# Both narrow projections with high and low weights side by side in one stationary tile, and the first projection unit worked token tile by token tile

**Profiler page.** One profiled execution on the slowest core, in us unless ns is written; L12 is line 12 of the kernel. 1 busy time (PEld: TensorE's weight loads), 2 busy tenths in 40 slices (PEclk: granted clock), 3 DMA queues, 4 the chain that ended last, 5 costly groups with the idle time before them and its releaser, 6 DMA issues.

```text
span 1375.2 us, 18090 instructions
## 1 busy us (share of the span) xinstructions
PE 1339.8 (97%) x6451; PEld 1052.0 (76%) x6451; DVE 701.6 (51%) x1294; ACT 552.2 (40%) x1001; POOL 229.5 (17%) x232
## 2 busy tenths in 40 slices
PE   8999999999999999999999989997999999999998
PEld 7777688888888888888777854445888888888887
DVE  4459887543443333233888678765444334333222
ACT  5336665433333322222463456664433332332221
POOL 2057571221111111011000001011211111110010
PEclk9999999999999999999999999999999999999999
DMA  7322222333333333332244200000333333343221
GB/s 227 92 62 62 62 62 66 92 91 103 92 93 105 92 109 107 103 93 74 85 126 120 77 16 1 1 2 1 92 92 92 103 95 92 102 119 105 86 62 61
DMA packets 203944, 114.11 MB, mean 83 GB/s; under 512 B 5712, under 2 KB 200528, under 8 KB 203760
## 3 DMA queue, kind: packets, MB, share of 16 engines
q1 hardware_dynamic: 203264, 112.97, 28.0%
q0 software_dynamic: 416, 0.35, 0.3%
q10 hardware_dynamic: 208, 0.06, 0.0%
HBM read 111.27 MB, written 2.10 MB: 82 GB/s over the span
## 4 chain that ended last, share of the span: by engine, by line
PE 85%; DVE 6%; ACT 4%; issue 3%; POOL 2%; DMA 0%; DVEq 0%; POOLq 0%; SPq 0%; ACTq 0%
PE acc L591 24%; PE acc L592 24%; PE acc L593 24%; PE acc L1074 2%; PE aux L1061 2%; PE acc L1021 1%; PE aux L1021 1%; DVE w_low L498 1%; ACT score L1471 1%; ACT w_high L479 1%; PE acc L1003 1%; PE acc L679 0%; PE aux L713 0%; PE aux L591 0%; PE acc L1084 0%
## 5 line engine op out<-in xcount | busy, mean ns | idle before, releaser
L498 DVE TENSOR_TENSOR w_low<-raw,w_high 128x1024 fp32r<-128x1024 f32 (+1 forms) x187 | 247.6, 1324 | 519.4 <-ACT w_high L479 519.2
L591 PE MATMUL acc<-y_high,w_high 128*128 128x512 f32 x992 | 391.9, 395 | 2.5 <-DVE w_low L490 2.0
L593 PE MATMUL acc<-y_high,w_low 128*128 128x512 f32 x992 | 386.6, 390 | 0.0
L592 PE MATMUL acc<-y_low,w_high 128*128 128x512 f32 x992 | 386.2, 389 | 0.0
L479 ACT ACTIVATE w_high<-raw 128x1024 fp32r<-128x1024 f32 (+1 forms) x187 | 206.8, 1106 | 329.2 <-PE acc L593 322.2
L591 PEld LDWEIGHTS acc<-y_high,w_high 128*128 128x128 f32 x992 | 185.8, 187 | 43.2 <-DVE w_low L490 3.4
L593 PEld LDWEIGHTS acc<-y_high,w_low 128*128 128x128 f32 x992 | 185.7, 187 | 39.9
L592 PEld LDWEIGHTS acc<-y_low,w_high 128*128 128x128 f32 x992 | 185.9, 187 | 38.8 <-issue 0.7
L591 PE MATMUL acc<-ffn_high,w_high 128*128 128x512 f32 (+1 forms) x374 | 141.0, 377 | 0.0
L592 PE MATMUL acc<-ffn_low,w_high 128*128 128x512 f32 (+1 forms) x374 | 140.8, 377 | 0.0
L593 PE MATMUL acc<-ffn_high,w_low 128*128 128x512 f32 (+1 forms) x374 | 140.8, 377 | 0.0
(11 more groups left out here) (308 smaller groups left out, 1681.7 us busy)
## 6 DMA issues: line engine op xcount, KB each, us to landing
raw<-in_l_w_in_dram SPq DMA_DIRECT2D x44, 512.0 KB, 3.7
raw<-in_l_w_gate_dram SPq DMA_DIRECT2D x44, 512.0 KB, 3.7
raw<-in_l_w_up_dram SPq DMA_DIRECT2D x44, 512.0 KB, 3.7
raw<-in_l_w_down_dram SPq DMA_DIRECT2D x32, 704.0 KB, 4.5
raw<-in_l_w_out_dram SPq DMA_DIRECT2D x16, 512.0 KB, 3.5
x_rows<-in_x_dram SPq DMA_DIRECT2D x4, 512.0 KB, 5.0
raw<-in_l_cmp_w_k_dram SPq DMA_DIRECT2D x4, 512.0 KB, 3.7
raw<-in_l_cmp_w_v_dram SPq DMA_DIRECT2D x4, 512.0 KB, 3.6
```

The costliest lines, as they stand in the source:

```text
L498: dve.tensor_tensor(dst, src, high.bitcast(F32), ALU.subtract).then_inc(S("split_low"), 1)
L591: pe.matmul(o, ah, bh, start=first, stop=False)
L592: pe.matmul(o, ah, bl, start=False, stop=False)
L593: return pe.matmul(o, al, bh, start=False, stop=last)
```

**Old kernel.**

| what | value |
|---|---|
| median of 3 runs | 1374.83 us (1374.56 to 1377.83) |
| profiled execution | 1377.12 us, span 1375.2 us |
| TensorE (PE) busy | 1339.8 us, 97% of the span |
| weight loads (PEld) busy | 1052.0 us, 76% |
| VectorE (DVE) busy | 701.6 us, 51% |
| ScalarE (ACT) busy | 552.2 us, 40% |
| chain that ended last | PE 85%, DVE 6%, ACT 4%, issue 3%, POOL 2% |
| granted TensorE clock, mean | 0.995 |

**Computes.**

```python
def mlstm_diff_mixer(y, pos, layer_idx, w_in, ...):
    qk_m, v_m, o_m, i_pre, f_pre, q_d, k_d, v_d = split_cols(y @ w_in, EVEN_SPLITS)
    ...
    log_i = (i_pre + b_igate).astype(jnp.float32).transpose(0, 2, 1)
    log_f = jax.nn.log_sigmoid((f_pre + b_fgate).astype(jnp.float32)).transpose(0, 2, 1)
    h_m = mlstm_chunkwise(heads(q_m), heads(k_m), heads(v_m), log_i, log_f)
    ...

def nsa_mixer(y, pos, w_in, ..., b_gate, w_out):
    q, k_c, v_c, k_s, v_s, k_w, v_w, gate_pre = split_cols(y @ w_in, ODD_SPLITS)
    ...
    gates = jax.nn.sigmoid(gate_pre.reshape(B, S, NSA_HEADS, 3) + b_gate).reshape(B, S, G, HPG, 3)
    ...

# the trunk: y = rmsnorm(x, l0_mix_norm); h = x + mlstm_diff_mixer(y, ...); h = h + swiglu_ffn(h, ...)
#            y = rmsnorm(h, l1_mix_norm); h = h + nsa_mixer(y, ...);        h = h + swiglu_ffn(h, ...)
```

**Modification.** The narrow units IF and GT put the high part of the weights in columns 0 to 63 of a stationary tile and the low part in columns 64 to 127. One matmul with `yh` then gives high by high in the first 64 rows of PSUM and low by high in the other 64, and a second one adds high by `yl` to the first 64: 2 matmuls for a slice of features, in place of 3. The two halves are added afterwards: for IF by VectorE (products into `gsum` and `godd`, then two sums), for GT behind the turn into tokens (two additions, not one). The sums for lambda move from behind VM 0 to behind VM 1.

At the start the load of unit 0 goes between the first and the other three tiles of x; the first gain gets a semaphore and a turn of its own; x goes through PSUM banks 6 and 7; and unit VD 0 is worked in four pieces, each as soon as its token tile is turned and split. The 10 matmuls on constants ahead of VD 0 go; 4 stand ahead of the first tile of x and 2 behind it.

```diff
         elif kind == "IF":
             b = 6
+        elif kind == "X":
+            b = 6 + k % 2
...
+        def narrow_parts(u, part):
+            tiles = wh[u % SPL][:, 0:KT * P].rearrange("p (k n) -> p k n", n=P)[:, :, 64 * part:64 * part + 64]
+            if u == FIRST["IF"]:
+                return tiles.rearrange("p k (g h) -> p k g h", h=32)[:, :, :, 0:4]
+            return tiles[:, :, 0:48]
...
-            for u in range(RAW):
+            load_rows(0)
+            load_unit(0)
+            for i in range(1, TT):
+                load_rows(i)
+            for u in range(1, RAW):
                 load_unit(u)
...
                 for k in range(KT):
-                    mm = mm3(ps(tile)[0:n, :], wh[s][:, k * n:(k + 1) * n], wl[s][:, k * n:(k + 1) * n],
-                             yh[:, tcol(k)], yl[:, tcol(k)], k == 0, k == KT - 1)
+                    both, high = wh[s][:, col(k)], wh[s][:, k * P:k * P + 64]
+                    if k:
+                        pe.matmul(ps(tile)[0:64, :], high, yl[:, tcol(k)], start=False, stop=False)
+                    mm = pe.matmul(ps(tile)[:, :], both, yh[:, tcol(k)], start=(k == 0), stop=(k == KT - 1))
+                    if k == 0:
+                        pe.matmul(ps(tile)[0:64, :], high, yl[:, tcol(k)], start=False, stop=False)
...
+            def first_tokens(i):
+                tile = ("VD", i)
+                wait_bank(pe, tile)
+                for k in range(2):
+                    if i == 0 and k == 0:
+                        pe.wait_ge(S("first_low"), 1)
+                    elif i == 0:
+                        unit_split(0)
+                    if i < TT - 1:
+                        pe.wait_ge(S("y_tile_low"), 2 * i + k + 1)
+                    else:
+                        pe.wait_ge(S("y_low"), k + 1)
+                    y = slice(k * T + i * P, k * T + (i + 1) * P)
+                    mm = mm3(ps(tile)[:, :], yh[:, y], yl[:, y], wh[0][:, tcol(k)], wl[0][:, tcol(k)], k == 0, False)
+                if i == TT - 1:
+                    mm.then_inc(S("unit_done"), 1)
...
-            for w in range(10):
-                pe.matmul(aux[:, 0, 0:256], ident, kc[:, 0:256], start=True, stop=True)
-            for j in range(4):
+            warm(4)
+            rows_in(0)
+            pe.transpose(aux[:, 1, 0:8], prow[0:8, 0:P], ident[0:8, 0:8]).then_inc(S("gain_turned"), 1)
+            warm(2)
+            rows_in(1)
+            first_tokens(0)
+            rows_in(2)
+            first_tokens(1)
+            rows_in(3)
+            first_tokens(2)
...
+            first_tokens(3)
+            for j in range(1, 4):
                 token_unit(AT["VD", j], [("VD", i) for i in range(4)], j, True)
...
-                        mm = pe.transpose(aux[:, 2, 48 * i:48 * i + 48], gpre[:, col(i)], ident[0:48, 0:48])
+                        mm = pe.transpose(aux[:, 2, col(i)], gpre[:, col(i)], ident)
...
+            rows_taken(0)
+            act.activation(wh[0][:, 0:T], raw[0][:, 0:T], ACT.Copy).then_inc(S("first_high"), 1)
+            act.activation(wh[0][:, T:2 * T], raw[0][:, T:2 * T], ACT.Copy).then_inc(S("split_high"), 1)
+            act.wait_ge(S("first_gain"), 1)
+            first_y(0)
+            for i in range(1, 3):
+                rows_taken(i)
+                first_y(i)
+            split_high(act, 1)
+            rows_taken(3)
+            first_y(3)
...
+                    dve.tensor_tensor(gsum, ps(("IF", 0))[0:64, :], rinv[0:64, :], ALU.mult)
+                    dve.tensor_tensor(godd, ps(("IF", 0))[64:128, :], rinv[64:128, :], ALU.mult)\
...
+                    dve.scalar_tensor_tensor(out=fpre, in0=gsum[32:36, :], scalar=bif[32:36, 1:2], in1=godd[32:36, :],
+                                             op0=ALU.add, op1=ALU.add).then_inc(S("f_pre"), 1)
+                    dve.tensor_tensor(ipre, gsum[0:4, :], godd[0:4, :], ALU.add).then_inc(S("i_pre"), 1)
...
+                        dve.tensor_tensor(g3, sides[:, :, 0, :], bgate.unsqueeze(1).to_broadcast([P, TT, 48]),
+                                          ALU.add).then_inc(S("gates_high"), 1)
+                        dve.wait_ge(S("gates_high"), 1)
+                        dve.tensor_tensor(g3, g3, sides[:, :, 1, :], ALU.add).then_inc(S("gates_added"), 1)
```

More of the change, by code:

```diff
@@ L98 @@
 HALVED = [u + 1 for u, (name, _) in enumerate(UNIT_LIST) if name in ("C1K", "C1V") and UNIT_LIST[u + 1][0] != "VSW"]
+NARROW = [FIRST[name] for name in ("IF", "GT")]
 WIDTH = {"IF": KT * 8, "GT": KT * 48, "DN0": UNIT, "DN1": UNIT}
@@ L347, in trunk @@
         ipre, fpre = row("i_pre", 41, 1)[0:4, :], row("f_pre", 42, 1)[0:4, :]
+        gsum, godd = row("gate_sums", 43, 1)[0:64, :], row("gate_odd", 40, 1)[0:64, :]
         Gh = row("ffn_high", 0, HT, F32R)
@@ L352, in trunk @@
         qraw = row("q_raw", 0, 8)
-        gpre = row("gate_pre", 31, 1)[0:48, :]
+        gpre = row("gate_pre", 31, 1)
         selm = row("sel_mask", 0, 4)
@@ L453, in load, with narrow_raw @@
             eng.dma_start(view, src).then_inc(S(f"raw_in{u % RAW}"), 16)
-        def if_columns(w):
-            return w[:, 0:KT * 64].rearrange("p (k g h) -> p k g h", g=2, h=32)[:, :, :, 0:4]
+        def narrow_parts(u, part):
[3 more added lines that the diff above has]
+            return tiles[:, :, 0:48]
+        def narrow_raw(u):
+            flat = raw[u % RAW]
+            if u == FIRST["IF"]:
+                return flat[:, 0:KT * 8].rearrange("p (k g h) -> p k g h", g=2, h=4)
+            return flat[:, 0:KT * 48].rearrange("p (k n) -> p k n", n=48)
         def split_high(act, u, it=0, per=0):
@@ L476, in split_high @@
             dst, src = wh[u % SPL][:, 0:w], raw[u % RAW][:, 0:w]
-            if u == FIRST["IF"]:
-                dst, src = if_columns(wh[u % SPL]), src.rearrange("p (k g h) -> p k g h", g=2, h=4)
+            if u in NARROW:
+                dst, src = narrow_parts(u, 0), narrow_raw(u)
             act.activation(dst, src, ACT.Copy).then_inc(S("split_high"), 1)
@@ L494, in split_low @@
             dst, src, high = wl[u % SPL][:, 0:w], raw[u % RAW][:, 0:w], wh[u % SPL][:, 0:w]
-            if u == FIRST["IF"]:
-                dst, high = if_columns(wl[u % SPL]), if_columns(wh[u % SPL])
-                src = src.rearrange("p (k g h) -> p k g h", g=2, h=4)
+            if u in NARROW:
+                dst, src, high = narrow_parts(u, 1), narrow_raw(u), narrow_parts(u, 0)
             dve.tensor_tensor(dst, src, high.bitcast(F32), ALU.subtract).then_inc(S("split_low"), 1)
@@ L527, in _, with load_rows @@
             sp.dma_start(kc[:, 0:256], consts[:, 0:256]).then_inc(S("ident_in"), 16)
-            for i in range(TT):
+            def load_rows(i):
                 sp.dma_start(xnat[:, i * D:(i + 1) * D], A["x"][0, i * P:(i + 1) * P, :]).then_inc(S(f"x_in{i}"), 16)
@@ L648, in gate_spread, with narrow_unit @@
                               grow[0:4, 6 * T:7 * T], start=True, stop=True).then_inc(S("negM_rows"), 1)
-            def narrow_unit(u, tile, n):
+            def narrow_unit(u, tile):
                 s = u % SPL
@@ L668, in norm_rows @@
                 pe.matmul(aux[:, 1, :], ones, tmp[3][:, 0:T], start=True, stop=True).then_inc(S("norm_rows"), 1)
-            pe.wait_ge(S("ident_in"), 16)
[L672 to L680, removed]
@@ L681, in _, with warm, rows_in @@
-            pe.wait_ge(S("params_in"), 160)
+            def warm(count):
+                for w in range(count):
+                    pe.matmul(aux[:, 0, 0:256], tmp[3][:, 0:P], tmp[3][:, 0:256], start=True, stop=True)
+            def rows_in(i):
+                pe.wait_ge(S(f"x_in{i}"), 16)
+                for half in range(2):
+                    tile = ("X", 2 * i + half)
+                    wait_bank(pe, tile)
+                    for q in range(4):
+                        f = i * D + (4 * half + q) * P
+                        mm = pe.transpose(ps(tile)[:, col(q)], xnat[:, f:f + P], ident)
+                    mm.then_inc(S("x_turned"), 1)
@@ new lines, in _ @@
+            pe.wait_ge(S("warm_in"), 1)
+            warm(4)
+            pe.wait_ge(S("ident_in"), 16)
+            rows_in(0)
+            pe.wait_ge(S("gain_in"), 16)
+            pe.transpose(aux[:, 1, 0:8], prow[0:8, 0:P], ident[0:8, 0:8]).then_inc(S("gain_turned"), 1)
[6 more added lines that the diff above has]
+            first_tokens(2)
+            pe.wait_ge(S("params_in"), 144)
@@ L691, in _ @@
                     norm_rows(0)
-            narrow_unit(AT["IF", 0], ("IF", 0), 64)
+            narrow_unit(AT["IF", 0], ("IF", 0))
             for j in range(4):
@@ L969, in _ @@
                 feature_unit(AT["Q", 5 + j], ("Q", 5 + j))
-            narrow_unit(FIRST["GT"], ("GT", 0), 48)
+            narrow_unit(FIRST["GT"], ("GT", 0))
             def cmp_scores(i):
@@ L1151, in _ @@
                 act.dma_start(prow[8 * n:8 * n + 8, 0:P], A[name].rearrange("(m p) -> m p", p=P))\
-                   .then_inc(S("params_in"), 16)
```

(80 more changed lines are left out.)

**Outcome.** About level: a run takes 0.21% less time than it did.

The changed kernel took 1373.38 us (median of 8 runs, 1371.21 to 1376.48), the kernel before in the same comparison 1375.07 us (median of 8). The ratio is 0.9979, with a 95% interval from 0.9969 to 0.9989: 2.9 us less, 1.5 to 4.3 by the interval. The ratio is not the quotient of the two medians, which lie 1.7 us apart.

A forecast was written before the change was run, and what follows sets the result against it. The prediction took TensorE, busy for 97% of the span, as the bound. Start 3.2, IF 1.8 and GT 0.5 us summed to 5.5 us less: 1369.3 us, between 1366.5 and 1372.8 in 8 of 10 cases.

The forecast's parts named there:

- the smaller chance: Whole kernel: a time within 0.3% of the kernel before, given 0.30; faster by over 0.3% (under 1370.7 us) had 0.66.
- The start, forecast 3.2 us: Start of the kernel: VD 0 worked in pieces between the turns of x lets VD 1 begin near 17.8, not 21.2 us.
- the last piece of the first unit: Start: last piece of VD 0 put at 14.5 to 16 us, as ScalarE waits for unit 1 before the last tile's split.
- The second unit: Start: VD 1 begins near 17.8 us, after VectorE's low part of unit 1, the parameters and two slices of y.
- IF, forecast 1.8 us: Unit IF: eight matmuls fewer at 0.23 us each give 1.8 us, which stay despite one more VectorE pass.
- The gate rows: Behind IF: ready at 59.2 us, some 3 us ahead of their turn in VM 3, so IF's gain stays.
- GT, forecast 0.5 us: Unit GT: 1.8 us less, but TensorE already waits 1.0 us for VectorE's gates, with an addition more; 0.5 us counted.
- All of it passed on by a TensorE that has no slack later.: Rest of the kernel: the full 5.5 us gained reaches the end, giving 1369.3 us.
- the way to a slower kernel: Waits between VD 0's pieces keep TensorE's clock low into VD 1, GT's followers delayed: 7 us, near 1377; slower had 0.04.

**Why the prediction came out as it did.**

The forecast was 5.5 us less (1369.3 us); measured were 2.9 us less, ratio 0.9979 (0.9969 to 0.9989). The direction held, the size was half, and the gain stayed within the 0.3% that had been given the smaller chance. The ratio, put on the 1374.83 us from which the forecast was counted, gives 1371.9 us, inside the stated range; the median of 1373.38 us itself lies above its end of 1372.8. Compared a second time, on another occasion, the same kernel had a ratio of 0.9959 (0.9947 to 0.9972), 6.3 us less by the medians: which of the two sides of the forecast comes out hangs on the clock.

**Main cause.** The schedule became 5.2 us shorter, nearly as forecast, and a lower clock took some of it back in the executions that were compared: 2.3 us by the ratio, 3.5 by the medians. GT with fewer matmuls puts TensorE ahead of VectorE: ahead of the second block of compressed scores it now waits 1.03 us for the mask, and in the profiled execution it then ran at 1.2 GHz through the rest of that block and half of the first VSW unit, whose 24 matmuls took 8.2 us and not 5.6. In six of the eight compared executions the mean granted clock was 0.992 to 0.994; of 38 executions of the kernel before that were timed afterwards none was under 0.995. With that wait made 2.06 us long, 9 of 11 executions had 0.994 or less, and the changed kernel was no faster than the one before (ratio 0.9996, 0.9987 to 1.0005). With GT put back as it was, no execution of five was under 0.995 and the ratio was 0.9963: about the gain of the changed kernel beside it (0.9959), without GT's part. The wait of 1.03 us does not bring the low clock each time: 9 of 25 executions with it had 0.994 or less (the changed kernel in both comparisons, and the kernel before with GT's part alone), and 3 of 60 without it.

Point by point:

- *The start, forecast 3.2 us.* Measured 2.8 in the two traces, and with the new start alone the kernel had a ratio of 0.9978, 3.0 us. A step in it was wrong: the last piece of the first unit was put at 14.5 to 16 us, and it ran from 16.95. It waited 1.52 us for the copy of the parameters, which share its PSUM bank, and that copy stood behind the low part of unit 1 on VectorE. The second unit had been put at 17.8 for other work that VectorE owed, and it began at about 18.3: that the two errors nearly met was luck.
- *IF, forecast 1.8 us.* Measured 1.84. The gate rows stayed in time, 4.4 us earlier like everything around them.
- *GT, forecast 0.5 us, since TensorE already waits for VectorE behind it.* The schedule bears it out: with GT's part alone in the kernel before, in an execution with no half clock up to there, 1.28 of the 1.8 to 1.9 us were gone behind the two waits. Which wait would take them was named only in part: 1.0 us is the new one ahead of the second block, and the old one for the gates grew from 1.02 to 1.21. But the price of this new wait was missed.
- *"All of it passed on by a TensorE that has no slack later."* This is the step that failed. TensorE passes a gain on only at the same clock. The lower clock was thought of, as the way to a slower kernel, but at the very start, between the pieces of the first unit, where the windows from 8 to 24 us show 1.00, and not behind GT. In the two profiled executions of the changed kernel the wait ahead of the second block is the same; with the half clock behind it 2.5 us of the gain were left at the end of the first VSW unit, without it 5.6.

The Trainium skill, "TensorE: Matmul & The Clock Gate", section "HAM oscillation — how this bites in real kernels", describes DMA waits of several microseconds between groups of matmuls that put TensorE to half its clock, so that the next group starts slow. The trace shows the same order of events behind a much shorter wait, for VectorE: a granted clock of 0.50 from 752 to 758 us, behind 1.03 us. In two other profiled executions with that wait it stayed at 1.00 there.

What stays open: why the same wait of 1.03 us was followed by the half clock in one profiled execution and not in two others, why the changed kernel had 0.994 or less in six of eight executions the first time and in one of six the second, and how much of the low clock in the compared executions lay at this place. Of the 5.8 us between the two profiled executions of the changed kernel 3.2 lay there, and 1.6 each at two later stretches (775 to 780 and 953 to 957 us); the kernel before has the second of these in its profile too, and another at 795 to 799. With the wait filled by matmuls the profile shows 1.00 there, but the time (ratio 0.9962) could not be told from the changed kernel beside it (0.9959).

**What to carry to other kernels.**

Work taken off the engine that bounds a kernel is worth only what the engine behind it can follow: here 1.8 us less for TensorE left half a microsecond and a new wait. Ask of each new idle time on TensorE, however short, what it does to the clock, above all next to small matmuls. A gain of a few tenths of a per cent is read from the places in the two traces where it comes in and where it goes. Equal mean clocks are only a rough guide: at 0.995 the changed kernel and the one before, on one chip, lay 6.5 us apart in the mean of their spans (1369.7 and 1376.2), and the places give 5.2.

**What the runs showed of the hardware that was not expected.**

The mean granted clock of one and the same kernel on one core differed between executions from 0.992 to 0.997, and the span went with it: 1366.7 us at 0.997, 1369.4 at 0.995, 1371.9 at 0.994 (changed kernel, one chip). The second time it was compared, it was 6.3 us faster than the kernel before by the medians (ratio 0.9959), the first time 1.7 (ratio 0.9979).

In the kernel before, too, a wait of 1.02 us stood ahead of a stretch at half clock in its profile, behind the wait for the gates:

```profile
768.00:770.00 2.00, 2.00 (x7) 1.53 (x6) 1.75 (x3) 0.60 (x1) 0.00 (x0) 0.50 0.87 262
```

This place shows it each time: in all eight profiles of this case TensorE waits 0.65 to 1.21 us for the gates, next to a block of 32 small matmuls, and a half clock begins in that wait or less than 1 us behind it. The new wait, of 1.03 us and also next to such a block, had it in one profile of three. A wait of 1.52 us at the start, ahead of the last piece of the first unit, left the clock at 1.00 (windows from 8 to 24 us of the changed kernel).
